# Half of the modulation products of a two-block transformer kernel move from VectorE to GpSimd and ScalarE

**Trace summary.** The page is one execution under the profiler, slowest core; times in us unless marked ns, Lnnn a source line. Parts: engine busy times, 40 slices in busy tenths (PEclk is TensorE's granted clock), DMA queues, the critical chain, the costliest instruction groups (busy, mean ns, idle before and its releaser), DMA issues.

```text
span 2823.5 us, 52496 instructions
## 1 busy us (share of the span) xinstructions
PE 2725.1 (97%) x22266; PEld 2676.5 (95%) x22266; DVE 1858.0 (66%) x2581; ACT 1340.4 (47%) x1942; POOL 142.2 (5%) x177
## 2 busy tenths in 40 slices
PE   4789999999999999999999999999999999999997
PEld 4789899999999999999999999999999999999997
DVE  7987977876788865555555556566465665664655
ACT  3355555554444554444444444444554454445543
POOL 0000000000001000000000010100000131000002
PEclk8899999999999999999999999999999999999998
DMA  8955677778889875555555555555445555554453
GB/s 334 373 207 165 206 240 252 246 258 271 285 297 326 271 236 180 181 187 185 182 184 183 184 183 164 183 179 177 153 150 181 193 174 180 179 173 157 149 170 107
DMA packets 162154, 584.86 MB, mean 207 GB/s; under 512 B 19041, under 2 KB 20321, under 8 KB 161793
## 3 DMA queue, kind: packets, MB, share of 16 engines
q1 hardware_dynamic: 157104, 566.86, 60.6%
q0 software_dynamic: 4528, 12.43, 1.4%
q10 hardware_dynamic: 288, 2.23, 0.2%
HBM read 574.05 MB, written 2.15 MB: 204 GB/s over the span
## 4 chain that ended last, share of the span: by engine, by line
PE 90%; DVE 9%; ACT 1%; issue 0%; DMA 0%; SPq 0%; ACTq 0%; DVEq 0%
PE bank L663 26%; PE bank L664 25%; PE bank L665 25%; DVE raw L1336 3%; PE bank L671 2%; PE bank L672 2%; PE bank L673 2%; DVE wlo L1295 2%; PE pS L706 1%; PE pO L729 1%; PE pT L718 1%; DVE XC L1749 1%; PE pS L759 1%; DMA CR<-in_c 0%; DVE MM L1443 0%
## 5 line engine op out<-in xcount | busy, mean ns | idle before, releaser
L1295 DVE TENSOR_TENSOR wlo<-raw,whi 128x1024 fp32r<-128x1024 f32 (+1 forms) x880 | 1080.1, 1235 | 709.3 <-ACT whi L920 707.0
L920 ACT ACTIVATE whi<-raw 128x1024 fp32r<-128x1024 f32 (+1 forms) x880 | 923.0, 1052 | 766.9 <-PE bank L665 690.5
L663 PE MATMUL bank<-Hhi,whi 128*128 128x256 f32 x4096 | 1176.8, 287 | 54.4 <-DVE Hlo L1376 49.0
L664 PE MATMUL bank<-Hlo,whi 128*128 128x256 f32 x4096 | 1163.9, 284 | 0.0
L665 PE MATMUL bank<-Hhi,wlo 128*128 128x256 f32 x4096 | 1163.4, 284 | 0.0
L663 PEld LDWEIGHTS bank<-Hhi,whi 128*128 128x128 f32 x4096 | 790.9, 193 | 66.7 <-issue 57.6
L664 PEld LDWEIGHTS bank<-Hlo,whi 128*128 128x128 f32 x4096 | 791.3, 193 | 0.6
L665 PEld LDWEIGHTS bank<-Hhi,wlo 128*128 128x128 f32 x4096 | 790.8, 193 | 0.0
L663 PE MATMUL bank<-Fh,whi 128*128 128x256 f32 x1024 | 289.8, 283 | 0.0
L664 PE MATMUL bank<-Fl,whi 128*128 128x256 f32 x1024 | 289.8, 283 | 0.0
L665 PE MATMUL bank<-Fh,wlo 128*128 128x256 f32 x1024 | 289.8, 283 | 0.0
(11 more groups left out here) (314 smaller groups left out, 3419.8 us busy)
## 6 DMA issues: line engine op xcount, KB each, us to landing
raw<-in_w_in SPq DMA_DIRECT2D x424, 512.0 KB, 3.7
raw<-in_w_ff SPq DMA_DIRECT2D x256, 512.0 KB, 3.7
raw<-in_ada SPq DMA_DIRECT2D x192, 512.0 KB, 5.2
raw<-in_w_out SPq DMA_DIRECT2D x96, 512.0 KB, 4.4
raw<-in_w_lru_out SPq DMA_DIRECT2D x32, 512.0 KB, 4.5
raw<-in_w_attn_out SPq DMA_DIRECT2D x32, 512.0 KB, 5.1
raw<-in_w_kv SPq DMA_DIRECT2D x32, 512.0 KB, 4.4
BT<-gtab POOLq DMA_DIRECT2D x32, 128.0 KB, 4.0
```

Of the source, the lines that this page charges most:

```text
L663: pe.matmul(o, h, xh[:, kt, :], start=start, stop=False, skip_group_check=True)
L664: pe.matmul(o, h, xl[:, kt, :], start=False, stop=False, skip_group_check=True)
L920: act.activation(whi[:, s, 0:el.n], raw[el.slot][:, 0:el.n], ACT.Copy).then_inc(s_hi, 1)
L1295: dve.tensor_tensor(wlo[:, s, 0:n], raw[el.slot][:, 0:n], v32(whi[:, s, 0:n]), ALU.subtract).then_inc(s_lo, 1)
```

**Starting point.**

| what | value |
|---|---|
| median of three executions | 2824.6 us (2823.46 to 2825.39) |
| the profiled execution, its time and its span | 2825.39 us, 2823.5 us |
| busy over the span: PE, DVE, ACT, POOL | 97%, 66%, 47%, 5% |
| chain that ended last: PE, DVE, ACT | 90%, 9%, 1% |
| PE, DVE, ACT, POOL busy from 0 to 200 us | 132.5, 165.8, 79.4, 4.3 us |
| PE, DVE, ACT, POOL busy from 300 to 500 us | 194.35, 164.56, 121.30, 8.51 us |
| PE, DVE, ACT, POOL busy from 500 to 900 us | 400.00, 311.17, 192.08, 12.05 us |
| chunk of the modulation on VectorE, 192 times | 1219 ns, the last one starts at 1014.3 us |
| 512 KB chunk of `w_in`, issue to landing, median | 3.7 us |

**Reference program.**

```python
def _rms_norm(x, g):
    xf = x.astype(jnp.float32)
    y = xf * lax.rsqrt(jnp.mean(xf * xf, axis=-1, keepdims=True) + EPS)
    return (y * g.astype(jnp.float32)).astype(x.dtype)

def _modulate(h, shift, scale):
    return h * (1.0 + scale[:, None, :]) + shift[:, None, :]
...
    c_act = jax.nn.silu(c)
    for l in range(DEPTH):
        mod = jnp.dot(c_act, w_ada[l]) + b_ada[l]          # 2048 -> 6 * 2048
        shift1, scale1, gate1, shift2, scale2, gate2 = jnp.split(mod, 6, axis=-1)

        h = _modulate(_rms_norm(x, norm1_g[l]), shift1, scale1)
        proj = jnp.einsum("bsd,de->bse", h, w_in[l])
...
        x = x + gate1[:, None, :] * jnp.einsum("bsd,de->bse", merged, w_out[l])
        h2 = _modulate(_rms_norm(x, norm2_g[l]), shift2, scale2)
```

**Modification.** Some modulation chunks are marked `pool`: in the first quarter the second, fifth and eighth of sixteen, in the other three quarters the six at places 0, 2, 5, 7, 10 and 12 (counted from 0), and every second chunk (the second half of each block) of the 128 that follow. For these, GpSimd multiplies by `CR` in place, and ScalarE later sums the row with the accumulator of an activation, scaled by 0.5, when it has passed three more elements of the stream; that frees the buffer. The scaling of `x` by the root (`scaled`) moves from VectorE to GpSimd, and the second of the two ScalarE passes of `norm1` (into `tslot`) becomes a two-scalar pass on GpSimd. The semaphore `s_ada` is replaced by one for VectorE's chunks, one for GpSimd's products and one for ScalarE's sums.

```diff
--- before.py
+++ after.py
@@ -75,6 +75,7 @@
     ord: int = 0
     g: int = 0
     kt: int = 0
+    pool: bool = False
     slot: int = 0
     landed: int = 0
     prev: int = -1
@@ -193,11 +194,13 @@
     order, rings = [], [(0, (0, 1, 2, 3, 4, 6, 7, 8, 9))]
     first_end = []
 
-    def modulation(block, half):
-        stream.append(Elem("ada", CH, ("ada", block, half), g=block, kt=half))
+    def modulation(block, half, pool):
+        stream.append(Elem("ada", CH, ("ada", block, half), g=block, kt=half, pool=pool))
 
     def quarter(q):
-        return [(c0 + 4 * q + i, h) for c0 in (16, 0) for i in range(4) for h in range(2)]
+        places = (1, 4, 7) if q == 0 else (0, 2, 5, 7, 10, 12)
+        blocks = [(c0 + 4 * q + i, h) for c0 in (16, 0) for i in range(4) for h in range(2)]
+        return [(b, h, n in places) for n, (b, h) in enumerate(blocks)]
 
     def weight(un, c):
         un.chunks.append(len(order))
@@ -205,7 +208,7 @@
         stream.append(Elem("w", 4 * un.width, (un.src, un.u, un.kc0 + un.corder[c]), ord=len(order) - 1))
 
     coming = quarter(0)
-    rest = [(b, h) for b in range(32, 96) for h in range(2)]
+    rest = [(b, h, h == 1) for b in range(32, 96) for h in range(2)]
     due = 0
     parts = [s[1] for s in steps if s[0] == "unit" and s[1].part]
     for _ in range(12):
@@ -237,7 +240,7 @@
 
 
     ring, owner, used = list(range(NRAW)), {}, [0] * NRAW
-    counts = {"split": 0, "ada": 0}
+    counts = {"split": 0, "ada_dve": 0, "ada_act": 0}
     done = []
     for i, el in enumerate(stream):
         allowed = [n for k, n in rings if k <= i][-1]
@@ -248,7 +251,7 @@
         el.slot, el.landed, el.prev, el.first = r, 16 * used[r], owner.get(r, -1), r not in owner
         owner[r] = i
 
-        key = "ada" if el.kind == "ada" else "split"
+        key = "split" if el.kind != "ada" else "ada_act" if el.pool else "ada_dve"
         counts[key] += 1
         done.append((key, counts[key]))
     for un in units:
@@ -477,8 +480,9 @@
 
     s_hi, s_lo, s_mm = sem("hi"), sem("lo"), sem("mm")
 
-    s_ct, s_cr, s_ada, s_mod = (sem(n) for n in ("ct", "cr", "ada", "mod"))
-    s_freed = {"split": s_lo, "ada": s_ada}
+
+    s_ct, s_cr, s_adv, s_adp, s_ads, s_mod = (sem(n) for n in ("ct", "cr", "adv", "adp", "ads", "mod"))
+    s_freed = {"split": s_lo, "ada_dve": s_adv, "ada_act": s_ads}
 
     kinds = list(dict.fromkeys(u.kind for u in units))
     s_ev = {k: sem(f"ev_{k}") for k in kinds}
@@ -533,11 +537,12 @@
             if el.kind == "mem":
                 mem_no[el.g, el.kt] = n_split
 
-    ada_no, n_ada = {}, 0
+    ada_no, counts = {}, {"ada_dve": 0, "ada_act": 0}
     for i, el in enumerate(stream):
         if el.kind == "ada":
-            n_ada += 1
-            ada_no[i] = n_ada
+            counts[done[i][0]] += 1
+            ada_no[i] = (counts["ada_dve"], counts["ada_act"])
+    ada_all = tuple(counts.values())
 
 
     tensors = {"Z": (Zh, Zl), "G": (Gh, Gl)}
@@ -906,6 +911,7 @@
 
     def scalar(act):
         side, pos = Agenda(), 0
+        later = []
 
         def feed(upto):
             nonlocal pos
@@ -927,6 +933,15 @@
                         act.wait_ge(s_pv, 48)
                     act.activation(MH[el.g][:, 4 * q:4 * q + 4, :], raw[el.slot][:, :].rearrange("p (b s) -> p b s", b=4),
                                    ACT.Copy).then_inc(s_hi, 1)
+                elif el.pool:
+                    later.append(i)
+
+                while later and later[0] <= i - 3:
+                    k = later.pop(0)
+                    el = stream[k]
+                    act.wait_ge(s_adp, ada_no[k][1])
+                    act.activation(raw[el.slot][:, :], raw[el.slot][:, :], ACT.Copy, scale=0.5,
+                                   accum_out=mod2[:, el.g:el.g + 1] if el.kt else mod[:, el.g:el.g + 1]).then_inc(s_ads, 1)
 
         def norm1(q):
             act.wait_ge(s_mod, q + 1)
@@ -934,10 +949,6 @@
                 act.wait_ge(s_xr, b // 2 + 1)
                 act.activation(Hhi[:, b, :], XR[:, b, :], ACT.Identity, scale=A1v[:, b:b + 1],
                                bias=mod[:, b:b + 1]).then_inc(s_hh, 1)
-                if b >= 4:
-                    act.wait_ge(s_h, b - 3)
-                act.activation(tslot(b), XR[:, b, :], ACT.Identity, scale=A1v[:, b:b + 1],
-                               bias=mod[:, b:b + 1]).then_inc(s_slp, 1)
 
         def gates(j, n):
             yield from ticks(n)
@@ -1300,7 +1311,8 @@
 
         def sums(i):
 
-            dve.wait_ge(s_ada, ada_no[i])
+            dve.wait_ge(s_adv, ada_no[i][0])
+            dve.wait_ge(s_ads, ada_no[i][1])
 
         def first_columns(q):
 
@@ -1332,10 +1344,11 @@
                 if el.kind != "ada":
                     low(i, el)
                     continue
-                dve.wait_ge(s_raw[el.slot], el.landed)
-                dve.scalar_tensor_tensor(out=raw[el.slot][:, :], in0=raw[el.slot][:, :], scalar=0.5, in1=CR[el.kt][:, :],
-                                         op0=ALU.mult, op1=ALU.mult,
-                                         accum_out=mod2[:, el.g:el.g + 1] if el.kt else mod[:, el.g:el.g + 1]).then_inc(s_ada, 1)
+                if not el.pool:
+                    dve.wait_ge(s_raw[el.slot], el.landed)
+                    dve.scalar_tensor_tensor(out=raw[el.slot][:, :], in0=raw[el.slot][:, :], scalar=0.5, in1=CR[el.kt][:, :],
+                                             op0=ALU.mult, op1=ALU.mult,
+                                             accum_out=mod2[:, el.g:el.g + 1] if el.kt else mod[:, el.g:el.g + 1]).then_inc(s_adv, 1)
                 if i in first_end:
                     first_columns(first_end.index(i))
                 elif el.g >= 32 and el.g % 8 == 7 and el.kt:
@@ -1364,18 +1377,11 @@
             dve.wait_ge(s_vc, t)
             dve.tensor_tensor(Rv, r, R3, ALU.mult).then_inc(s_rv, 1)
 
-        def scaled(q):
-
-            for j in (2 * q, 2 * q + 1):
-                dve.tensor_tensor(XR[:, 2 * j:2 * j + 2, :], RES[:, 2 * j:2 * j + 2, :], over(Rv, 2), ALU.mult).then_inc(s_xr, 1)
-
         def norm1(q):
             for b in range(4 * q, 4 * q + 4):
                 dve.wait_ge(s_hh, b + 1)
                 dve.wait_ge(s_slp, b + 1)
                 dve.tensor_tensor(Hlo[:, b, :], tslot(b), v32(Hhi[:, b, :]), ALU.subtract).then_inc(s_h, 1)
-            if q < 3:
-                scaled(q + 1)
 
         def log1p_exp(e, d, s, q, p, k):
 
@@ -1822,8 +1828,6 @@
         root(-1, EPS, False)
         feed(8)
         newton(-1, R4)
-        dve.wait_ge(s_rv, 1)
-        scaled(0)
         feed(first_end[0])
         for st in steps:
             if st[0] == "mark":
@@ -1865,7 +1869,32 @@
 
 
     def gpsimd(pool):
-        side = Agenda()
+        side, pos = Agenda(), 0
+
+        def feed(upto):
+            nonlocal pos
+            while pos <= upto:
+                el = stream[pos]
+                pos += 1
+                if el.pool:
+                    pool.wait_ge(s_raw[el.slot], el.landed)
+                    pool.tensor_tensor(raw[el.slot][:, :], raw[el.slot][:, :], CR[el.kt][:, :], ALU.mult).then_inc(s_adp, 1)
+
+        def scaled(q):
+
+            for j in (2 * q, 2 * q + 1):
+                pool.tensor_tensor(XR[:, 2 * j:2 * j + 2, :], RES[:, 2 * j:2 * j + 2, :], over(Rv, 2), ALU.mult).then_inc(s_xr, 1)
+
+        def norm1(q):
+
+            pool.wait_ge(s_mod, q + 1)
+            for b in range(4 * q, 4 * q + 4):
+                pool.wait_ge(s_xr, b // 2 + 1)
+                if b >= 4:
+                    pool.wait_ge(s_h, b - 3)
+                pool.tensor_scalar(tslot(b), XR[:, b, :], A1v[:, b:b + 1], mod[:, b:b + 1], ALU.mult, ALU.add).then_inc(s_slp, 1)
+            if q < 3:
+                scaled(q + 1)
 
         def load_bias(b):
 
@@ -1960,9 +1989,16 @@
 
         pool.dma_start(hot[:, :], d_hot).then_inc(s_hot, 16)
         pool.dma_start(relb[:, :], d_relb).then_inc(s_hot, 16)
+        pool.wait_ge(s_cr, 2)
+        feed(3)
+        pool.wait_ge(s_rv, 1)
+        scaled(0)
+        feed(first_end[0])
         for st in steps:
             if st[0] == "mark":
-                if st[1] == "bias":
+                if st[1] == "norm1":
+                    norm1(st[2])
+                elif st[1] == "bias":
                     pool.wait_ge(s_gsb, 1)
                     pool.memset(gsb[:, 0:128], NEG).then_inc(s_gms, 1)
                     pool.memset(gsb[:, 256:384], NEG).then_inc(s_gms, 1)
@@ -1981,7 +2017,8 @@
                 elif st[1] == "norm":
                     if st[2] == 1:
 
-                        pool.wait_ge(s_ada, n_ada)
+                        pool.wait_ge(s_adv, ada_all[0])
+                        pool.wait_ge(s_ads, ada_all[1])
                         pool.dma_start(cst[:, C_DUP:], d_cst[:, C_DUP:]).then_inc(s_cst2, 16)
                     side.start(norm(st[2]))
                 elif st[1] == "jobs":
@@ -1991,6 +2028,7 @@
                 continue
             un = st[1]
```

(1 more changed line is left out.)

**Outcome.** Slower: a run takes 1.5% more time than it did.

The changed kernel takes 2866.27 us (median of four, 2865.42 to 2867.14) where the kernel before takes 2824.73 us in the same comparison: ratio 1.0147, 95% interval 1.013 to 1.0166. It is 41.5 us slower.

The account below looks back on a forecast made before the run. VectorE sets the quarters' pace, then loads would bound them. Three savings of 0.5 us, losses of about 1 (first quarter) and 1.2 (last normalization), and 2 to 4 returned later: about 3 us faster, 2821.5 us, range 2811 to 2832.

Parts of the forecast that it names:

- The change takes 8.1 us per quarter from VectorE: First four quarters: six of sixteen modulation passes at 1.15 us plus 1.2 us of scaling leave VectorE, 8.1 us per quarter.
- the loads then become the next bound, at most 3.3 us of gain: Each quarter: 24 transfers of 0.524 MB at 410 GB/s take 30.7 us, so the gain is at most 3.3 us.
- GpSimd's own times: GpSimd in a quarter: estimated 2.6 us for a 128x1024 product, 1.30 us for a 128x256 two-scalar pass.
- the longer normalization that was feared: Normalization in a quarter: 4 x 1.30 us on GpSimd, before 8 x 0.49 on ScalarE.
- Held buffers let a quarter save only 0.5 us (33.5 us), and the first loses 1 us: Quarters: loads wait 12.4 us for the first handed-over buffer; 0.5 us saved three times, first quarter loses about 1 us.
- Later, where TensorE is always busy, the moved passes cost nothing: After the four quarters: TensorE is always busy, so passes moved to GpSimd cost nothing.
- The relief of VectorE between 300 and 500 us returns 2 to 4 us: Between 300 and 500 us: VectorE has less to do, which may return 2 to 4 us.
- Sum: about 3 us faster: Whole kernel: 0.5 us saved three times, about 1 and 1.2 lost, 2 to 4 returned; about 3 us faster.
- The strongest way to slower: Quarters: GpSimd products at 4 us beside busy VectorE, each quarter about 35 us, the first losing more; 2830.5 us in all.

**Why the prediction was wrong.**

The main cause of the 41.5 us is that VectorE's passes with two inputs in SBUF and GpSimd's passes that read SBUF run only in turn. With the 85 GpSimd products replaced by fills, which only write, and every wait kept, the kernel took 2827.6 us; with 21 products that no other engine waits for added to the kernel before, it took 2864.7 us. A product costs VectorE about 2.2 us and saves it one pass of 1.15 us. Where VectorE sets the pace, each chunk that moves is a loss.

The Trainium skill, "SBUF — State Buffer", section "Who interferes with whom", states this as a rule: a VectorE instruction with two SBUF inputs contends with a GpSimd instruction that reads SBUF, "not with one that only writes it", and whoever comes second waits for the whole of the other. The traces agree in all three points: 3.34 us per pass on both engines beside products, 1.22 us beside fills, and an addition of 128x8 elements that took 2.38 us behind a product. By this rule the change could have been priced before any run.

The trace of the kernel before shows it too: at 2173 us a low part of 128x1024 that starts beside a GpSimd product of 128x512 (1.29 us) takes 2.13 us, against 1.22 us alone.

The steps of the prediction, one by one:

- *The change takes 8.1 us per quarter from VectorE; the loads then become the next bound, at most 3.3 us of gain.* The first half failed, and it is the step that decides. It took the passes that stay to be as fast as before. They took 3.34 us beside a product, so six products per quarter add 6 x 2.2 = 13 us to VectorE. GpSimd's scaling passes add another 2 us: beside them a subtraction of 128x256 takes 1.44 us instead of 0.43, and a low part 2.3 us instead of 1.22. Against these 15 us stand the 8.1 us taken off and 1.3 us less of idle time on VectorE; a quarter was measured 6.0 us longer (39.96 instead of 33.97). The second half was not contradicted: with fills in place of the products the loads reached 409 GB/s in a stretch of 20 us, and three quarters took 33.8, 32.4 and 33.0 us, 0.1 to 1.6 us less than before.
- *GpSimd's own times: 2.6 us for a product, 1.30 us for a two-scalar pass.* The product was near (2.35 us undisturbed, 2.83 on average); the two-scalar pass took 0.73 us, so the longer normalization that was feared did not come. The 1.30 us were a mean that already held waits for VectorE: undisturbed, a two-scalar pass of that shape takes 0.55 us in the kernel before and in the changed one. The prediction priced GpSimd by how long its work takes, not by what it takes from VectorE.
- *Held buffers let a quarter save only 0.5 us (33.5 us), and the first loses 1 us.* With the holding unchanged but fills instead of products the quarters came near that (33.8, 32.4 and 33.0 us), and the first lost 2.0 us. So this is not where the time went: with the products the first quarter lost 6.2 us and each of the others 6.0, which together are the 24 us of the first stage.
- *Later, where TensorE is always busy, the moved passes cost nothing.* Wrong by 17.9 us, the difference between the changed kernel and one with only the first 64 chunks changed (2848.4 us). TensorE is not always busy there: from 860 to 1010 us it was busy for 148.0 us in the kernel before and for 138.7 us in the changed one. Two things met at the output projection and the second normalization: the turns, and the hold of a buffer until ScalarE's sum three elements later. Freeing the buffer after the product, with the sum left out, gave back 9.7 of the 17.9 us; how much of that is the hold and how much ScalarE's work was not separated. With fills in place of the products as well, TensorE had no gap left there (2820.5 us in all).
- *The relief of VectorE between 300 and 500 us returns 2 to 4 us.* It did so only with fills: compared matmul by matmul, that kernel went from 0.9 us ahead of the kernel before at 280 us to 4.0 at 400 us. The changed kernel lost 2.1 us in the same stretch.
- *Sum: about 3 us faster.* The terms as written, 3 x 0.5 - 1 - 1.2 + 2 to 4, give 1.3 to 3.3 us, so about 3 is the upper end. Against 41.5 us of loss this does not matter.
- *The strongest way to slower: products of 4 us beside a busy VectorE, 2830.5 us.* The place was right, and the sign. A product took 3.34 us there, less than feared, but the price was put on GpSimd's side alone and came out as 6 us instead of 41.5.

**What to carry to other kernels.**

Before elementwise work goes from VectorE to an idle GpSimd, ask what the passes read: a GpSimd pass that reads SBUF stopped VectorE's two-input passes for its whole length, so with 2.2 us on GpSimd for 1.15 us on VectorE the move lost even where nobody waited for its result. The sign in a profile is a mean that rises for passes that were not touched, with an engine that has fewer instructions and more busy time. And a buffer that passes through two engines before it is free takes a place from an in-order ring; at a stage without slack that can be paid in loads that start late (here the late sums, with their work on ScalarE, cost 9.7 us).

**What the runs showed of the hardware that was not expected.**

In the first stage the two engines alternated one pass at a time: four products and four VectorE passes took 3.34 us a pair, neither engine overtaking the other. It is not always so: at 2258 us in the kernel before, a two-scalar pass on GpSimd took 1.35 us instead of 0.55, while VectorE started two more passes of 0.48 us, neither of them delayed. The length of the waiting instruction does not matter; an addition of 128x8 elements took 2.38 us instead of 0.17. Waits of this kind also hide in GpSimd's means: the two-scalar pass over 128x256 has 0.73 us in the changed kernel's normalization and 1.30 us in the kernel's final part, and 0.55 us undisturbed in both.

A GpSimd fill of 128x1024 took 0.95 us and left VectorE's two-input passes at 1224 to 1238 ns. Some passes with one input did wait for it: a `tensor_scalar` of 128x2 elements took 0.88 us instead of 0.17 and ended with the fill beside it. One of 128x512 took 1.42 us instead of 0.42 beside a product. Passes whose other input lies in PSUM kept their time beside products (0.42 us for 128x256 with one input in PSUM and one in SBUF), and so did a `tensor_reduce` (0.42 us).

A product of two 128x1024 inputs takes GpSimd 2.35 us against 1.22 us on VectorE. The Trainium skill, "GPSIMD Engine Reference", section "Elementwise — side-by-side cycle accounting", gives 4497 against 2293 ns for 2048 elements, a ratio of 1.96; here it is 1.93, which agrees.
